# A hybrid decoder step on eight cores: the first input tiles in a transfer of their own, one weight split ahead of the squares, and the first sums of squares moved inside a projection chunk

## The edit

The first two input tiles of piece 0 get a transfer and a semaphore of their own, ahead of the one that brought four tiles and now brings two. On ScalarE the high part of the second weight unit (that of the B chunk) comes before the square of piece 0 instead of after it. On TensorE the sums of squares of piece 0 are no longer formed between chunks 0 and 1, but in chunk 1, behind its 16 matmuls with the high weights and ahead of its 8 with the low weights. Sums 1 and 2 stay where they were.

```diff
+        x_first = sem("x_first")
...
             load_unit(0)
+            sp.dma_start(xloc[:, 0:2, piece(0)], t["x_loc"][:, 0:2, piece(0)]).then_inc(x_first, 16)
             for c in range(2 * len(PIECES)):
                 i, h = divmod(c, 2)
-                part = slice(4 * h, 4 * h + 4)
+                part = slice(4 * h if c else 2, 4 * h + 4)
                 sp.dma_start(xloc[:, part, piece(i)], t["x_loc"][:, part, piece(i)]).then_inc(x_in[c], 16)
...
+            def later_sum(c):
+                if c:
+                    step_sum(c)
...
                         mm = pe.matmul(dst, lo[:, w], hH[:, k, piece(i)], start=False, stop=k == KD - 1)
+                if q == 1:
+                    step_sum(0)
                 if i == 0 and u:
                     pe.wait_ge(w_lo, u)
...
-                {"sum": step_sum, "rb": step_rb,
+                {"sum": later_sum, "rb": step_rb,
...
                 for k in range(KD):
-                    if k % 4 == 0:
+                    if c == 0 and k == 0:
+                        act.wait_ge(x_first, 16)
+                    elif k % 4 == (0 if c or k > 3 else 2):
                         act.wait_ge(x_in[2 * c + k // 4], 16)
                     act.activation(hH[:, k, piece(c)], xloc[:, k, piece(c)], ACT.Identity, scale=norms[:, k:k + 1]).then_inc(hH_done, 1)
                 if c:
                     act.wait_ge(ss_mm, c)
+                if c == 0:
+                    high_part(act, SPLIT_UNITS[1])
                 n = KD // 2 if c else KD
                 act.activation(sq[:, 0:n, :], xloc[:, 0:n, piece(c)], ACT.Square).then_inc(sq_act, 1)
                 if c == 0:
-                    high_part(act, SPLIT_UNITS[1])
                     high_part(act, SPLIT_UNITS[2])
```

More of the change, by code:

```diff
@@ L1155, in _ @@
             for here[0], (kind, *a) in enumerate(STEPS):
-                {"sum": step_sum, "rb": step_rb, "dtm": step_dtm, "dt1": step_dt1, "dt2": step_dt2, "chunk": step_chunk, "tb": step_tb, "t": step_t, "s": step_s, "y": step_y,
+                {"sum": later_sum, "rb": step_rb, "dtm": step_dtm, "dt1": step_dt1, "dt2": step_dt2, "chunk": step_chunk, "tb": step_tb, "t": step_t, "s": step_s, "y": step_y,
                  "g": step_g, "vt": step_vt, "sc": step_sc, "pt": step_pt, "pv": step_pv, "ks": step_ks,
```

## The computation

```python
def rmsnorm(x, w):
    xf = x.astype(jnp.float32)
    y = xf * lax.rsqrt(jnp.mean(xf * xf, axis=-1, keepdims=True) + RMS_EPS)
    return (y * w.astype(jnp.float32)).astype(x.dtype)
...
    h = rmsnorm(x, p['pre_mix_norm'])
    u = h @ p['w_in']
```

## The kernel as it stood

| | |
|---|---|
| time of the profiled execution | 783.48 us |
| its span, slowest core | 781.8 us (the other cores 780.6 to 781.7) |
| granted TensorE clock, mean of each core | 0.996 to 0.998 |
| TensorE matmul busy (PE) | 755.9 us, 97% |
| VectorE busy (DVE) | 413.1 us, 53% |
| ScalarE busy (ACT) | 321.7 us, 41% |
| GpSimd busy (POOL) | 138.6 us, 18% |
| chain that ended last | PE 86%, DVE 8%, ACT 2%, DMA 1% |

### One profiled run, no edit

The page is one execution under the profiler, slowest core; times in us unless marked ns, Lnnn a source line. Parts: engine busy times, 40 slices in busy tenths (PEclk is TensorE's granted clock), DMA queues, the critical chain, the costliest instruction groups (busy, mean ns, idle before and its releaser), DMA issues.

```text
span 781.8 us, 15609 instructions; the slowest of 8 cores (780.6 to 781.8 us)
## 1 busy us (share of the span) xinstructions
PE 755.9 (97%) x6497; PEld 733.6 (94%) x6497; DVE 413.1 (53%) x893; ACT 321.7 (41%) x532; POOL 138.6 (18%) x77
## 2 busy tenths in 40 slices
PE   3999999999999999999999999999999999999995
PEld 3889989999999999999999999999989999999995
DVE  2659898598776877766774111433342354111102
ACT  5656676277644765365583112433120212000100
POOL 1501121112111211210004336333000021000001
PEclk9999999999999999999999999999999999999998
DMA  8814535355435243123373227986698795999970
GB/s 237 262 29 124 161 83 134 82 153 147 112 78 161 67 93 87 54 82 83 89 207 98 81 82 208 299 255 176 183 283 257 195 309 162 281 288 290 275 246 29
DMA packets 45429, 127.47 MB, mean 163 GB/s; under 512 B 4768, under 2 KB 16832, under 8 KB 45248
## 3 DMA queue, kind: packets, MB, share of 16 engines
q1 hardware_dynamic: 44880, 125.32, 55.7%
q10 hardware_dynamic: 480, 1.16, 0.4%
HBM read 122.02 MB, written 11.16 MB: 170 GB/s over the span
## 4 chain that ended last, share of the span: by engine, by line
PE 86%; DVE 8%; ACT 2%; DMA 1%; issue 1%; POOL 0%; POOLq 0%; SPq 0%; DVEq 0%
PE ps L924 32%; PE ps L928 13%; PE ps L930 12%; PE ps L929 12%; PE ps L971 3%; DVE cacc L1515 3%; PE ps L935 2%; DMA xloc<-x_loc_dram 1%; PE ps L989 1%; PE ps L861 1%; PE ps L985 1%; PE ps L1074 1%; PE ps L862 1%; PE ps L972 1%; PE ps L881 1%
## 5 line engine op out<-in xcount | busy, mean ns | idle before, releaser
L928 PE MATMUL ps<-hH,wH 128*128 128x344 f32 (+3 forms) x600 | 193.2, 322 | 0.0
L930 PE MATMUL ps<-hH,wL 128*128 128x344 f32 (+3 forms) x600 | 188.3, 314 | 0.0
L929 PE MATMUL ps<-hL,wH 128*128 128x344 f32 (+3 forms) x600 | 188.1, 313 | 0.0
L575 POOL TENSOR_TENSOR wL<-wraw,wH 128x1024 fp32r<-128x1024 f32 x46 | 114.6, 2493 | 300.0 <-ACT wH L562 299.7
L928 PEld LDWEIGHTS ps<-hH,wH 128*128 128x128 f32 x600 | 112.9, 188 | 2.3
L930 PEld LDWEIGHTS ps<-hH,wL 128*128 128x128 f32 x600 | 112.9, 188 | 0.0
L929 PEld LDWEIGHTS ps<-hL,wH 128*128 128x128 f32 x600 | 112.8, 188 | 0.0
L1515 DVE SCALAR_TENSOR_TENSOR cacc<-craw,par,cacc 128x1035 f32<-128x1035 f32 (+1 forms) x72 | 108.6, 1509 | 6.9 <-ACT cacc L1264 5.2
L924 PE MATMUL ps<-mixs,wraw 128*128 128x136 f32 x784 | 91.4, 279 | 0.0
L924 PEld LDWEIGHTS ps<-mixs,wraw 128*128 128x128 f32 x784 | 91.1, 190 | 0.1
L924 PE MATMUL ps<-ownh,wraw 128*128 128x136 f32 x704 | 89.1, 281 | 0.0
(11 more groups left out here) (294 smaller groups left out, 1094.7 us busy)
## 6 DMA issues: line engine op xcount, KB each, us to landing
wraw<-w_stream_dram SPq DMA_DIRECT2D x186, 512.0 KB, 5.5
dr<-cum_scr SPq DMA_DIRECT2D x16, 328.0 KB, 4.6
xloc<-x_loc_dram SPq DMA_DIRECT2D x6, 688.0 KB, 12.5
vraw<-cache_dram SPq DMA_DIRECT2D x9, 256.0 KB, 11.9
kt<-keys_dram SPq DMA_DIRECT2D x4, 512.0 KB, 7.9
kvs_out<-cache_dram SPq DMA_DIRECT2D x2, 992.0 KB, 8.9
sT<-state_ssm_dram SPq DMA_DIRECT2D x16, 64.0 KB, 4.6
ssm_p_out<-sf SPq DMA_DIRECT2D x16, 64.0 KB, 3.5
```

What stands on the lines that cost most here:

```text
L575: eng.tensor_tensor(wL[u % RAW][:, :], wraw[u % RAW][:, :], wH[i % SPL][:, :].bitcast(F32), ALU.subtract).then_inc(low_signal(i)[0], 1)
L928: pe.matmul(bank(q), wh, sH[:, k, lo:hi], start=k == 0, stop=False)
L929: pe.matmul(bank(q), wh, sL[:, k, lo:hi], start=False, stop=False)
L930: mm = pe.matmul(bank(q), wl, sH[:, k, lo:hi], start=False, stop=end)
```

## A guess before measuring

ScalarE's string of work, not TensorE, was taken to bound the first 24 us. TensorE's removed 1.06 us wait and earlier start lay off that path, so the terms summed to 0.0 us: 783.8 us, range 782.8 to 785.2.

## On the chip

The edit hardly moved the run time (+0.37%).

The changed kernel took 787.60 us (median of 9 runs), the kernel before, in runs beside it, 783.91 us. In some executions of nearly every version part of the cores run at a lower clock and the time is 797 us or more; the comparable runs are those without this, 5 after with a median of 786.79 us and 6 before with 783.71. Their ratio is 1.0037, with a 95% interval of 1.0024 to 1.0051: slower by 0.37%, or 2.9 us.

A forecast was written before the change was run, and what follows sets the result against it.

The forecast's parts named there:

- What bounds the start is ScalarE's string of work: First 24 us: ScalarE's hH tiles, square, two weight casts, table load at 19.74 and root at 21.02 set the pace, not TensorE.
- The table load does not wait for the sums: ScalarE before the root: the table load runs at about 19.74 us without waiting for TensorE's sums.
- The sums would end near 20.9 us and hide behind the load: TensorE, chunk 1: sums end at 20.9 us, some 1.5 us later than before, hidden behind ScalarE's table load.
- the strongest way to a loss: TensorE's early matmuls at half pace for longer, or table load waiting for sums: spread 1.2 us later, time 785.0 us.
- Root, reciprocal and mask take 3.0 us, whenever they start: Root to spread: with the root at 21.0 us, the spread starts at 24.0, as before (21.02 to 24.02).
- The gain of TensorE turns into a longer wait, about 2 us, that costs nothing: TensorE ahead of the spread: waits about 2 us instead of 0.66, adding 0.0 us to the time.

## Review

### Why the prediction was wrong

The prediction was 783.8 us, no change, with a range up to 785.2 us. Measured were 787.60 us, and 1.0037 of the kernel before in the comparable runs (1.0024 to 1.0051), about 2.9 us more. The main cause is that the later sums let GpSimd's square of the next piece get ahead of VectorE's mask tile, which lies on the way from the root to the spread. The mask tile then waits until the square of 2.48 us is over (1.88 to 2.83 us instead of 0.52), and TensorE's wait behind it is followed by a fall of the clock. On some cores the two start within some hundredths of a microsecond of each other; where late sums put the root off by 0.4 us or more, GpSimd was first on every core traced without the hold. Holding only that square back until the mask tile was written, with all else of the change in place, took 783.25 us, 0.9996 of the kernel before (0.9988 to 1.0005).

Point by point:

- *What bounds the start is ScalarE's string of work.* This was right before the change (table load at 19.74 us, root at 21.03), and after it it stayed right on four of the eight cores. On the other four the root waited for TensorE's sums: by under 0.2 us on two, by 1.21 us on one, and by 1.69 us on the slowest, where it came at 22.55 us.
- *The table load does not wait for the sums.* This was right: it ran at 19.58 us on the slowest core, 1.5 us before the sums began.
- *The sums would end near 20.9 us and hide behind the load.* The sum itself is short: 16.8 for the end of chunk 0, 16 matmuls at 0.18 us and 1.39 us for the sums make 21.1 us, already no earlier than the root's 21.02, so there was no slack to hide in. (The 0.18 us was too much, the matmuls came 0.16 us apart.) On some cores the end was mis-sized by more, and that was enough. The sums ended at 19.8 to 21.1 us on six cores and at 21.9 and 22.5 us on two, where TensorE had a gap of 1.0 and 1.3 us in its first chunk and then went on at 0.29 us a matmul until 17.5 and 18.7 us. I had named this slow pace as the strongest way to a loss, and priced the whole at 1.2 us; on the slowest core the root came 1.5 us later than on the slowest before, at 22.55 against 21.03 us.
- *Root, reciprocal and mask take 3.0 us, whenever they start.* This is the step that failed. I carried the interval from 21.02 to 24.02 us over as a constant. Its largest part, the mask tile's 1.85 us, was itself a wait for GpSimd: before the change GpSimd was inside its two low parts from 18.85 to 23.60 us, and the mask tile ended 0.37 us after it. Alone the mask tile takes 0.52 us. The change moved one cast ahead of the square, so GpSimd finished its low parts between 21.2 and 22.3 us and was free for its square of 2.48 us at about the moment when the mask tile comes up. On five cores the mask tile was first, root to spread took 1.7 us, and the spread started at 21.7 to 22.8 us, up to 1.3 us sooner than before. On three it was second, took 1.88 to 2.83 us, and the spread started at 25.0 to 25.6 us. One of them lost by 0.02 us, with its root only 0.05 us late, and paid 2.3 us for it: root to spread took 3.98 us. On the other two, the slowest core among them, it took 3.02 us, the figure I had carried over, but by a new wait: GpSimd's square, which waits for the same sums as the root, started 0.2 us after them and 1.0 us ahead of the mask tile. So on the slowest core the terms that missed in size were the end of the sums and the clock below; without the wait for GpSimd the mask tile would have given back 1.36 us there (1.88 less 0.52).
- *The gain of TensorE turns into a longer wait, about 2 us, that costs nothing.* The wait came, 1.63 and 2.59 us on the two slowest cores, but it was not free. After it the granted clock stood at 0.50 (1.2 GHz) for the next matmuls, which cost 1.59 us on the slowest core. I had put that at nothing. With ten matmuls put into the wait no clock fell in the profiled execution, and the ratio was 1.0018 (1.0008 to 1.0028) instead of 1.0037 (1.0024 to 1.0051): about half of the loss.

Of the three parts of the change, the new place of the sums is the one that is needed for the loss. With only the sums put back between the chunks the kernel took 783.72 us (ratio 1.0005, 0.9997 to 1.0014), though the early transfer and ScalarE's new order stayed. With only the early transfer undone the loss stayed: 785.82 us in the profiled execution, GpSimd first on six of eight cores, and in all six runs a slowest core of 783.7 to 784.8 us, against 781.3 to 782.9 us before, the two cores at 795 us or more in five of them left out. And with ScalarE's old order but the sums inside the chunk, the sums were late on all cores, GpSimd was first on all eight, and the kernel took 787.86 us. That kernel with GpSimd's square held back took 785.44 and 785.89 us in two runs, still some 1.8 us above the kernel before: sums this late, near 2 us behind ScalarE on every core, cost time of their own as well.

The Trainium skill, "SBUF — State Buffer", section "Who interferes with whom", says that a VectorE instruction with two SBUF inputs contends with a GpSimd instruction that reads SBUF, that this contention is an exclusive lock on a shared pair of ports, and that the order of issue decides who blocks. The traces agree: the mask tile (two SBUF inputs) took 0.52 us when it began first, and ended 0.37 to 0.38 us after GpSimd's square when it did not; on a core where the mask tile won by 0.01 us the square took 2.84 us instead of 2.48.

Two things stay open. Where the square was held back, the latest spread of any core started at 22.59 us instead of 24.02, and the slowest span of the profiled execution was 780.7 us instead of 781.8, yet the time over all runs was not measurably better (0.9996, 0.9988 to 1.0005). In part this is the choice of execution: the profiled one was the fastest of the eleven, and in the others the slowest core took 781.0 to 782.1 us, against 781.3 to 782.9 us before. Sums as late as 22.5 us would bring its spread to about 24.2 us (an estimate: 23.64, where the mask tile started on the slowest core, and 0.52 and 0.05 us), but those runs left no trace. And the wait does not always bring the clock down: after the change one core waited 1.63 us and kept it at 1.00, another waited 1.63 us and lost it, and in the kernel with ScalarE's old order all eight waited 1.62 to 2.07 us there and two lost it.

### What to carry to other kernels

Before a link of a chain is carried over as a constant, ask what its duration was made of: a VectorE instruction with two SBUF inputs that takes 1.85 us once and 0.52 us another time, in the same kernel, is waiting for GpSimd. Moving work to GpSimd earlier moves the moment at which it can block VectorE, so look at what GpSimd will be doing when the critical VectorE instruction comes up, and at whether both wait for the same semaphore, and order the two by a semaphore rather than by luck. With eight cores and the slowest as the metric, a race that is won on five of them is lost.

### What the runs showed that I had not expected

- The order of two instructions 0.02 us apart decided 2.3 us: mask tile 0.52 us when first, 2.83 us when second.
- A wait of TensorE of 1.6 to 2.6 us was followed, on two of three cores that had one, by a granted clock of 0.50, and on the slowest core that cost as much (1.59 us) as the spread was late (1.55 us).
- TensorE's first matmuls ran at 0.29 us each where later ones ran at 0.16, while the records of the granted clock show 1.00 for both. On the core with a gap of 1.31 us in its first chunk this lasted from 9.4 to 18.7 us, on the slowest core before the change from 11.4 to 14.5 us.
